# Own scan of a hybrid encoder block on 8 cores: opening, slot plan and order of instructions changed, with four-piece fetches in the scan before it

## What was changed

The own scan's masks become shared constants: they are fetched once, at the start of the foreign scan, which reads a part of them. The first three weight tiles of the own scan are fetched at the end of the foreign block's list of transfers, once its projections are done. In the own scan no tile runs ahead of level 0; the 22 jobs fill 22 of the 24 slots of the four steps in the same order except for the places of the third bonus and gate jobs. ScalarE does the copies out of PSUM and the weight splits ahead of a level and the rest behind it, and VectorE splits weights ahead of the copies' followers; some operations of the chain move by one level. On TensorE the scores of the next step are one level later, and the update of the state and the outputs of a step, before in one piece, are taken apart (`run_s`, `run_y`). In the foreign scan, a segment's normalised tokens (1032 KB) are fetched in four transfers that start after 0, 2, 4 and 6 more tiles of the segment at work, where before one transfer started after none.

```diff
@@ -263,6 +263,7 @@
         self.half, self.rest = (sc.sb(n, [P, NCOL]) for n in ("half", "rest"))
         self.halve = sc.sb("halve", [P, 1])
         self.idents = sc.sb("idents", [P, C], F16)
+        self.masks = sc.sb("maskA", [P, 2, 2, C]), sc.sb("maskL", [P, 2, 6, C]), sc.sb("maskF", [P, 2, C], F16)
 
 
 HEADS = (slice(0, C), slice(C, P))
...
@@ -322,7 +323,7 @@
         K = sc.sb("K", [P, HP, OWN])
         sg, rate = rooms
         flags = sc.sb("flags", [P, 2, FAR])
-        mA, mL, mF = sc.sb("maskA", [P, 1, C]), sc.sb("maskL", [P, LV, C]), sc.sb("maskF", [P, 1, C], F16)
+        mA, mL, mF = b.masks[0][:, 0, 0:1, :], b.masks[1][:, 0], b.masks[2][:, 0:1, :]
         proj = [sc.ps(f"proj{n}") for n in range(2)]
         small = sc.ps("small")
         ring = [sc.ps(f"ring{n}", (P, 2, UN, C)) for n in range(2)]
...
@@ -342,8 +343,8 @@
         x_done, x_left, g_done, g_left, v_done, v_left = sc.sems("x_done x_left g_done g_left v_done v_left")
         res_done, res_left, dv_done, inv_done = sc.sems("res_done res_left dv_done inv_done")
         sx_done, sx_left, su_done, su_left, ss_done, s_placed = sc.sems("sx_done sx_left su_done su_left ss_done s_placed")
-        consts = [(ones, "ones"), (keep, "keep"), (idn, "ident"), (ids, "idents"), (mA, "maskA_far"),
-                  (mL, "maskL_far"), (mF, "maskF_far"), (flags, "flags")]
+        consts = [(ones, "ones"), (keep, "keep"), (idn, "ident"), (ids, "idents"), (flags, "flags"),
+                  *zip(b.masks, ("maskA", "maskL", "maskF"))]
         whole = lambda t: t[tuple(slice(None) for _ in t.shape)]
         zero = [whole(St[1]), state[:, 0], Z[0][:, 0]]
         N_ZERO = len(zero) + 2
...
@@ -420,8 +421,10 @@
                 sp.wait_ge(lw_lo_done, s)
                 sp.dma_start(whole(lst), d["lora"][s]).then_inc(lst_in, 16)
                 if 2 <= s < NSEG:
-                    sp.wait_ge(proj_done, NS * (s - 1))
-                    sp.dma_start(hT[s % 2], d["s_hT"][s - 2]).then_inc(hT_in[s % 2], 16)
+                    for n in range(2):
+                        for k in (slice(0, KT // 2), slice(KT // 2, KT)):
+                            sp.wait_ge(proj_done, NS * (s - 1) + 4 * n + k.start // 2)
+                            sp.dma_start(hT[s % 2][:, n, k, :], d["s_hT"][s - 2][:, n, k, :]).then_inc(hT_in[s % 2], 16)
 
             sp.wait_ge(exps, 2 * NSTEP)
             sp.wait_ge(decayed_done, 3 * NSTEP)
...
@@ -430,6 +433,10 @@
                 sp.dma_start(rst[h], d["w_in"][NS + h]).then_inc(r_in, 16)
             for number in finished:
                 sp.sem_clear(range(number, number + 1))
+            sp.wait_ge(w_lo_done, NS + HP)
+            sp.wait_ge(proj_done, NS * FAR)
+            for dst, sem, name in zip(own_wst, own_w_in, "chb"):
+                sp.dma_start(dst, d["w_in"][NS + EXTRA.index((name, 0))]).then_inc(sem, 16)
 
         @block.gpsimd
         def _(pool):
...
@@ -903,7 +910,7 @@
                 if part == 0:
                     after(pe, raw_full, n - 1)
                     if j == 0 and s >= 2:
-                        pe.wait_ge(hT_in[s % 2], 16 * (s // 2))
+                        pe.wait_ge(hT_in[s % 2], 64 * (s // 2))
                     if s == 0 or j >= NS:
                         pe.wait_ge(w_lo_done, j + 1)
                 place = j if j < NS else j - NS
...
@@ -1137,15 +1144,13 @@
 
     NSTEP = OWN // C
     UN, LV = HP, 6
-    NW, NR = len(wst) + 1, 4
-
-
-    plan = [[("c", 0), ("h", 0), ("b", 0)],
-            [("c", 1), ("h", 1), ("b", 1), ("c", 2), ("h", 2), ("b", 2)],
-            [("g", 0), ("g", 1), ("bonus", 0), None, ("c", 3), ("h", 3)],
-            [("b", 3), ("gate", 0), ("gate", 1), ("gate", 2), ("gate", 3), ("bonus", 1)],
-            [("bonus", 2), ("bonus", 3), None, None, None, None]]
-    AHEAD = len(plan[0])
+    NW, NR = len(wst), 4
+
+
+    plan = [[("c", 0), ("h", 0), ("b", 0), ("c", 1), ("h", 1), ("b", 1)],
+            [("c", 2), ("h", 2), ("b", 2), ("g", 0), ("g", 1), ("bonus", 0)],
+            [("c", 3), ("h", 3), ("b", 3), ("gate", 0), ("gate", 1), ("gate", 2)],
+            [("gate", 3), ("bonus", 1), ("bonus", 2), ("bonus", 3), None, None]]
     by_slot = [job for row in plan for job in row]
     SLOT = [slot for slot, job in enumerate(by_slot) if job]
     JOBS = [by_slot[slot] for slot in SLOT]
...
@@ -1153,8 +1158,8 @@
     TILES = [n for n, job in enumerate(JOBS) if job in EXTRA]
     tile_of = {n: e for e, n in enumerate(TILES)}
     split_at = {SLOT[n] - 2: e for e, n in enumerate(TILES)}
-    GATE_AT = AHEAD + LV + 3
-    KEYS_AT = {AHEAD + LV + 1: 0, AHEAD + 2 * LV + 4: 1, AHEAD + 3 * LV: 2, AHEAD + 3 * LV + 1: 3}
+    GATE_AT = 2 * LV + 1
+    KEYS_AT = {LV + 1: 0, 3 * LV: 1, 3 * LV + 1: 2, 3 * LV + 2: 3}
     with ExitStack() as stack:
         sc = Scope(nc, stack, "own")
 
...
@@ -1226,14 +1227,9 @@
         @block.sync
         def _(sp):
             def load_w(e):
-                if e >= NW:
-                    sp.wait_ge(w_lo_done, e - NW + 1)
+                sp.wait_ge(w_lo_done, e - NW + 1)
                 sp.dma_start(wst[e % NW], d["w_in"][NS + EXTRA.index(JOBS[TILES[e]])]).then_inc(w_in[e % NW], 16)
 
-            for e in range(NW):
-                load_w(e)
-            for dst, src in consts:
-                sp.dma_start(whole(dst), d[src]).then_inc(const_in, 16)
             sp.dma_start(gst[:, 0, :], d["g_up"][0:P, :]).then_inc(gst_in, 16)
             sp.dma_start(gst[0:GR, 1, :], d["g_up"][P:P + GR, :]).then_inc(gst_in, 16)
             for e in range(NW, len(TILES)):
...
@@ -1302,12 +1298,15 @@
                     act.wait_ge(conv_done, h + 1)
                     copy(oc_hi[:, h, :], conv[h % 2][:, :], oc_hi_done)
 
-            def beside(slot):
+            def before_level(slot):
 
                 if slot - 1 in job_at:
                     job(job_at[slot - 1])
                 if slot in split_at:
                     split_w(split_at[slot])
+
+            def beside(slot):
+
                 if slot == GATE_AT:
                     split_gate()
                 if slot - 2 in job_at:
...
@@ -1354,22 +1353,23 @@
             decays(0)
             split_w(0)
             split_w(1)
-            for slot in range(AHEAD):
-                beside(slot)
             for k in range(NSTEP):
                 more = k + 1 < NSTEP
                 for l in range(LV):
-                    beside(AHEAD + LV * k + l)
+                    before_level(LV * k + l)
                     level(k, l)
                     if k and l == 0:
                         run_x(k - 1)
                     if k and l == 1:
                         run_u(k - 1)
                     if more and l == 1:
+                        decays(k + 1)
                         turn_vk(k)
-                        decays(k + 1)
                     if more and l == 2:
                         turn_b(k)
+                    beside(LV * k + l)
+            before_level(LV * NSTEP)
+            beside(LV * NSTEP)
             run_x(NSTEP - 1)
             run_u(NSTEP - 1)
 
...
@@ -1447,10 +1447,10 @@
                 nc.vector.tensor_tensor(q, q, own_t[:, O_R, h, :], ALU.mult).then_inc(rk_done, 1)
 
             def beside(slot):
+                if slot in split_at:
+                    split_w(split_at[slot])
                 if slot - 1 in job_at:
                     job(job_at[slot - 1])
-                if slot in split_at:
-                    split_w(split_at[slot])
                 if slot == GATE_AT:
                     split_gate()
                 if slot - 2 in job_at:
...
@@ -1539,27 +1539,23 @@
             decayed(0)
             raised(0)
             split_w(0)
-            dve.wait_ge(const_in, 16 * len(consts))
-            split_w(1)
             scores_b(0)
             high_n(0)
-            beside(0)
-            scores_k(0)
             level(0, 0)
-            beside(1)
-            beside(2)
+            split_w(1)
             for k in range(NSTEP):
                 more = k + 1 < NSTEP
                 for l in range(LV):
                     if k and l == 0:
                         residual(k - 1)
+                        correct(k - 1)
                     if l == 0:
-                        low_n(k)
-                    if k and l == 0:
-                        correct(k - 1)
+                        scores_k(k)
                     if l:
                         level(k, l)
-                    if more and l == 1:
+                    if l == 1:
+                        low_n(k)
+                    if more and l == 2:
                         decayed(k + 1)
                     if more and l == 3:
                         raised(k + 1)
...
@@ -1570,8 +1566,8 @@
                         high_n(k + 1)
                     if more and l == 5:
                         level(k + 1, 0)
-                        scores_k(k + 1)
-                    beside(AHEAD + LV * k + l)
+                    beside(LV * k + l)
+            beside(LV * NSTEP)
```

(67 more changed lines are left out.)

## The program it belongs to

```python
def reference(x, ...):                                # x (1, 2048, 1024), float32
    h = _rmsnorm(x, norm1_w)
    p = h @ w_in                                      # columns: r, k, v, decay, rate, gate; then b, c, h of the convolution
    ps, pc = p[..., :D_SHIFTED], p[..., D_SHIFTED:]
    ps = ps + mu * (0.5 * (prev(ps) + next(ps)) - ps) # centred token shift
    # 8 heads of 64, forward and backward, each with its own decay w and rate a:
    #   S_t = S_{t-1} (diag(w_t) - kk_t^T (a_t * kk_t)) + v_t^T k_t ;  y_t = S_t r_t
    # y = y_f + y_b, normalised by head, plus bonus (r . k . r_k) v, times the gate
    o_rwkv = _rwkv7_mixer(r, k, v, xw, xa, xg, ...)
    o_conv = b * conv_w3(c * h)                       # depthwise, width 3
    x = x + concatenate([o_rwkv, o_conv]) @ w_out
    x = x + (silu(g @ w_gate) * (g @ w_up)) @ w_down  # g = _rmsnorm(x, norm2_w)
    return _rmsnorm(x, norm_f_w)
```

## Baseline

| what | value |
|---|---|
| time, median of 3 runs | 931.67 us (931.42 to 931.8) |
| time of the profiled execution | 934.72 us |
| span of the core shown (core 2, the slowest) | 932.9 us |
| spans of all cores | 915.4 to 932.9 us |
| busy PE / VectorE / ScalarE | 815.1 / 611.7 / 568.5 us |
| `own_proj` matmuls of the 14 tiles, high and low weights | 39.7 + 31.1 us, 336 matmuls |

### Its profile

How to read it: one execution, slowest core, us unless ns; L and a number is a source line. 1 busy time by engine, 2 the same in 40 slices (tenths; PEclk the granted TensorE clock), 3 DMA queues, 4 the chain that set the end, 5 groups by cost and what they waited for, 6 DMA issues and landing times. The chain is left out here.

```text
span 932.9 us, 33139 instructions; the slowest of 8 cores (915.4 to 932.9 us)
## 1 busy us (share of the span) xinstructions
PE 815.1 (87%) x14872; PEld 655.0 (70%) x14872; DVE 611.7 (66%) x982; ACT 568.5 (61%) x1056; POOL 1.8 (0%) x15
## 2 busy tenths in 40 slices
PE   3556979999989989999998858998878799999996
PEld 2545757887878868888786747787766377777774
DVE  3965467777767777777877655656453856555554
ACT  6846657778777777876878634553335654444442
POOL 0000000000000000000000000000000000000000
PEclk9668989999999999999999778999998979999999
DMA  8983101001010010100002006200203375555521
GB/s 268 325 232 95 58 2 60 4 14 49 3 60 4 14 48 3 60 3 15 3 4 93 2 26 210 100 26 2 94 3 132 163 262 211 204 204 204 203 91 46
DMA packets 20092, 83.93 MB, mean 90 GB/s; under 512 B 3136, under 2 KB 3776, under 8 KB 15600
## 3 DMA queue, kind: packets, MB, share of 16 engines
q1 hardware_dynamic: 19952, 81.82, 25.7%
HBM read 74.42 MB, written 7.39 MB: 88 GB/s over the span
## 5 line engine op out<-in xcount | busy, mean ns | idle before, releaser
L912 PE MATMUL far_proj<-all_hT,far_w_hi 128*128 128x258 f16 x1216 | 217.5, 280 | 18.1 <-DVE far_w_lo L836 9.8
L912 PE MATMUL far_proj<-all_hT,far_w_lo 128*128 128x258 f16 x608 | 169.2, 278 | 0.6 <-issue 0.6
L446 ACT ACTIVATE far_GV<-far_pg 128x512 f16<-128x512 f32 x154 | 84.5, 598 | 93.1 <-PE far_pg L277 93.0
L912 PEld LDWEIGHTS far_proj<-all_hT,far_w_hi 128*128 128x128 f16 x1216 | 110.1, 100 | 40.7 <-DVE far_w_lo L836 10.0
L821 DVE TENSOR_TENSOR far_X<-far_pg,far_maskL 128x512 f16<-128x512 f32 x70 | 48.2, 689 | 53.1 <-PE far_pg L277 52.7
L912 PEld LDWEIGHTS far_proj<-all_hT,far_w_lo 128*128 128x128 f16 x608 | 59.9, 98 | 10.9 <-issue 0.9
L2121 ACT ACTIVATE ffn_sig<-ffn_g 128x256 f32<-128x256 f32 x22 | 8.4, 384 | 72.8 <-PE ffn_u L2185 72.8
L1260 ACT ACTIVATE own_GV<-own_pg 128x512 f16<-128x512 f32 x44 | 24.1, 594 | 46.6 <-PE own_pg L277 46.6
L277 PEld LDWEIGHTS far_pg<-far_GV,far_Nh 64*64 64x64 f16 x1344 | 34.3, 109 | 23.8 <-issue 20.1
L253 PE MATMUL n_t<-n_ident,n_xn 128*128 128x128 f32 (+1 forms) x136 | 25.5, 374 | 28.0 <-DVE n_xn L223 16.1
L277 PE MATMUL far_pg<-far_GV,far_Nh 64*64 64x64 f16 x1344 | 43.4, 196 | 6.3 <-issue 3.4
(11 more groups left out here) (325 smaller groups left out, 2282.8 us busy)
## 6 DMA issues: line engine op xcount, KB each, us to landing
all_arrays<-w_in SPq DMA_DIRECT2D x23, 512.0 KB, 5.7
n_x<-x SPq DMA_DIRECT2D x16, 512.0 KB, 7.0
all_ffn_st_gu<-w_gu SPq DMA_DIRECT2D x8, 1024.0 KB, 6.0
all_arrays<-w_gu SPq DMA_DIRECT2D x7, 1024.0 KB, 6.0
ffn_st_gu<-w_gu SPq DMA_DIRECT2D x7, 1024.0 KB, 6.1
s_hT<-n_hT SPq DMA_DIRECT2D x6, 1032.0 KB, 9.6
all_hT<-s_hT SPq DMA_DIRECT2D x6, 1032.0 KB, 6.2
all_ffn_st_d<-w_down SPq DMA_DIRECT2D x8, 512.0 KB, 6.9
```

The costliest lines, as they stand in the source:

```text
L446: nc.scalar.activation(dst, src, ACT.Copy, scale=scale).then_inc(sem, 1)
L912: ins = nc.tensor.matmul(proj[n % 2][:, 0:SEGW], w[:, place, k, :], hT[s % 2][:, h, k, :], start=(k == 0 and t == 0), stop=(k == KT - 1 an ...
```

## Forecast, written ahead of the run

TensorE was taken as nearest its limit in the own scan, but not full. The opening's 10.2 us less 8 us of tiles gives 2.2, plus 3 from waits makes 5.2 us: 926.5 us, range 922.5 to 931.

## On the chip

The kernel now needs 1.2% less time.

The changed kernel takes 0.9883 of the time of the kernel before (95% interval 0.9862 to 0.9905), which is 10.9 us of 931.8 us less, 8.9 to 12.9 by the interval: 920.9 us. This is from undisturbed executions (921.26 and 920.56 us); in others some cores ran at a lower clock, and they are left out. The profiled execution took 921.26 us; its slowest core, now core 4, has a span of 919.5 us.

The account below looks back on a forecast made before the run.

Parts of the forecast that it names:

- The foreign scan's part: Foreign scan, masks and token pieces: moves transfers that no listed wait of TensorE names, so priced at zero.
- The opening: Own scan's start: only the masked copy left between the two scores, first level at about 566.8 us, 10.2 us earlier.
- three tiles' 8 us: Tiles once ahead of the first level go back among the levels, costing 8 us; net gain 2.2 us if levels are full.
- The even plan: Own scan's levels: evener plan, later scores and separate outputs fill TensorE's 7.3 us of waits for masked copies; given 3 us.
- The feared rival: Own scan's levels: VectorE's masked copies 1 us later at each of eight levels, 934 us; chance of slower 0.07.

## Looking back

### Why the prediction was right about the own scan and wrong about the sum

The gain has two causes of about equal size, and the prediction had one. It forecast 5.2 us, all from the own scan, for a time of 926.5 us; measured were 10.9 us, for 920.9 us. The cause it lacked is in the foreign scan: a segment's tokens came in one burst of 1032 KB that stopped TensorE, and no longer do.

**The step that failed: "The foreign scan's part (masks, token pieces) moves transfers that no listed wait of TensorE names, so I price it at zero."** It is worth half of the whole. With nothing but the four spread transfers put into the kernel before, the time fell by 6.6 us (4.8 to 8.5). With only the token fetch of the changed kernel put back to one transfer, its time rose by 5.2 us. The reasoning asked who waits for the tokens, and nobody does: they are fetched a segment ahead. But TensorE stops at the end of such a transfer. In the kernel before, the 1032 KB of a segment take 6.0 to 6.6 us from issue to landing on core 2, and TensorE stops there for 3.4 us and then for most of 4 us has half the clock (granted 0.58 in that stretch). Between 240 and 360 us that core has two such stops, of 1.5 and 3.4 us, 4.9 us together, and a mean granted clock of 0.97 over the 120 us is, as an estimate, work of another 3.6 us; in the changed kernel the same core begins the own scan 8.0 us earlier (550.5 against 558.5). The stop had been visible before: the page puts 3.4 us of TensorE's idle time ahead of the `far_pg` matmuls of the foreign scan to "issue", with no engine and no transfer named, and I had passed over it because it names nobody.

What TensorE lacks is, as far as the records tell, its own instructions. The idle time is put to issue, no operand is named as missing, and on core 2 the queue q8, one of two named instruction, moves nothing between 326 and 333 us while 1.04 MB of tokens pass; its packet comes at 333 us, and TensorE resumes at 335.6. In the 4 us before it stops TensorE does 298 instructions, more than a packet holds by the count below. Core 5, with a stop of the same length, shows the same order, and so does core 2 with the four transfers issued together (nothing on q8 from 328 to 336 us, stop of 4.5 us). That q8 is TensorE's is inferred from shares: it carries 1.93 of the 2.11 MB that the two instruction queues move, 91%, and the two TensorE rows of the page are 29744 of 33139 instructions, 90%. The Trainium skill, "Runtime: NRT & Kernel Launch", section Instruction fetch mechanics, says that an engine's sequencer drives a DMA queue of its own and streams instructions in blocks of 16 KiB, 256 instructions. The trace agrees: 1.93 MB in 118 packets is 16.4 KB each, and 29744 instructions are 252 for each packet. The same section calls the cost of crossing a block mostly hidden; here TensorE's stops put to issue were at most 1.2 us with a quarter of the tokens under way, and up to 3.4 us with all of them. The moment at which a fetch of instructions is asked for isn't in the records, so that it queued behind the tokens is inferred from the order of arrival, and why TensorE resumes only some 2 us behind the packet stays open. That the bytes under way together make the stop is shown. Cutting the transfer of the kernel before into four and issuing them together left the time as it was (1.0000 of before) and the stops at up to 4.5 us; the same four spread over six tiles of projection took away all such stops above 1.2 us and brought the clock between 240 and 360 us to 1.00 on all eight cores.

The metric makes this larger. Before, cores 2 and 5 had a 3.4 us stop and were the slowest two, while cores 0 and 6 had none above 1.6 us; what decides which core is hit was not tried. On average the foreign scan became 3.4 us shorter; the core that ends last began its own scan 3.7 us earlier (558.5 and 554.8 us), and that core, not the average, is timed. With the four spread transfers alone the cores' spans fell by 3.0 us on average in the profiled execution, and the slowest core's time by 6.6 us over all.

**The opening was right in mechanism and size.** I had the first level at 8.3 us after the first scores instead of 18.5 (the terms add to 8.2), and three tiles' 8 us of TensorE's time going back among the levels. Measured on the same core, core 2: 8.6 us after the first scores. The average of the cores went from 16.5 to 7.6 us. TensorE's idle time between the two scores is 1.4 us, as forecast (1.3). Only the clock was left out: on the changed kernel's slowest core the second scores run in 1.96 us where I had kept 3.6, and the first level comes 6.7 us after the first scores; on core 2 the granted clock is 0.50 in these scores. In the changed kernel with masks and first weights fetched late again the first level came at 10.9 us on average and the time was 2.9 us longer (their intervals just overlap), with VectorE up to 4.1 us in wait for the last mask.

**The even plan was right in direction, and its size came out near by two larger terms that offset each other.** I let 3 us of the three tiles' time vanish in TensorE's waits. From the first level to the last output matmul the cores grew by 4.4 us on average, with about 8 us of tiles put in, so 3.6 us vanished. TensorE's idle time in that stage fell by more, from 16.5 to 10.5 us on average; the wait for VectorE's masked level copies is 2.9 us of it on core 2 (10.1 and 7.2 us). A part was lost again to the clock, which the forecast left out: on five of the eight cores, the slowest among them, the granted clock of the stage is 0.94 and it takes 137.0 us; on the other three it is 0.96, as on seven of the eight cores before, and the stage takes 134.4 us. The feared rival, VectorE's masked copies delayed by 1 us at each of eight levels, didn't come, as the wait for them fell. (Its 8 us against the forecast's 5.2 would give 934.5 us, where I wrote 934.) The own scan alone is worth 5.7 us (3.9 to 7.5) of time, measured as the changed kernel with one token transfer against the kernel before, and the forecast was 5.2.

**Additivity.** 6.6 us for the transfers alone and 5.7 us for the own scan alone make 12.3 us; together they gave 10.9 (8.9 to 12.9). Both lie on every core's path one behind the other, and within the intervals they add.

### What to carry to other kernels

A transfer that nobody waits for can still cost time (here 6.6 us of 931.8): look at what else uses the transfer engines while it is under way, the engines' instructions first, and read the stops of TensorE that are put to "issue" against the windows of the queues. Spread a large prefetch over the time that is there for it; cutting it without spreading it did nothing here. On several cores read these stops core by core: here the two slowest were the two with the longest stops.

### What the runs showed of the hardware

- Four transfers of 258 KB issued together held up TensorE as long as one of 1032 KB (stops of 4.5 and 3.4 us, ratio of times 1.0000, 0.9977 to 1.0022).
- A stop of 3.4 us in the midst of dense work was followed by 4 us with a granted clock of 0.58, and a stop of 4.5 us by a stretch of 4 us at 0.50, which is 1.2 GHz. With stops of at most 1.2 us the clock stayed at 1.00 from 240 to 360 us.
- While 1.04 MB of tokens passed, the instruction queue with 91% of the instruction bytes moved no packet for 7 us (cores 2 and 5 of the kernel before), and TensorE stopped for 3.4 us. With 0.26 MB under way a packet of it passed beside them (core 2 of the changed kernel, 326 to 331 us).
- The stops don't hit all cores alike: the longest, of 3.4 us, were on cores 2 and 5 of the kernel before, and on core 7 of the changed kernel with one transfer, each in one profiled execution.
